# Keys transposed on VectorE instead of TensorE, with the block store later in the queue, and the first three weight slots staged in fp32 with the mixer constants early

## The diff under test

The keys are no longer transposed by TensorE. VectorE transposes each head's scaled keys in 32x32 blocks into `kT` (`key_blocks`, four instructions per pass) and then moves the blocks to their place in `kptm` (`key_rows`, sixteen copies of 32 partitions per pass), where norm steps stood before from pass 2 on; the norm steps come later, and the store of a finished block and the load of the next come behind one more ring load in SyncE's order. At the start, three weight units instead of two are staged in fp32, in buffers of their own and in larger pieces; the third is cast by ScalarE. The square sums of block 1 go through TensorE (eight matmuls) instead of VectorE and GpSimd. The small mixer constants are loaded in the first stage into the unused key tile, and the sums of the spatial weights are made during the first FFN's input product.

```diff
-    wf_d = dram_in("w_first", (2, 8, 128, 512))
+    wf_d = dram_in("w_first", (3, 4, 128, 1024))
...
+    kT = sb("kT", (128, 4, T), BF16)
+    cst = kT[:].rearrange("p h n -> p (h n)").bitcast(F32)
...
+    mtf, vbmf = mt[:].rearrange("p c n -> p (c n)").bitcast(F32), vbm[:].rearrange("p c n -> p (c n)").bitcast(F32)
+    first = [[EEf[:, 1024 * q:1024 * q + 1024] for q in range(4)],
+             [Gf[:, 1536 + 1024 * q:2560 + 1024 * q] for q in range(4)],
+             [mtf[:, 0:1024], mtf[:, 1024:2048], vbmf[:, 0:1024], vbmf[:, 1024:2048]]]
...
-    H1f = H[1][:].rearrange("p c n -> p (c n)").bitcast(F32)
-    u_st, walr_st, wal_st = H1f[:, 0:128], H1f[:, 128:384], H1f[:, 384:896]
-    ws_parts = [H[1][:].rearrange("p c n -> p (c n)")[:, 2048:3072], H[1][:].rearrange("p c n -> p (c n)")[:, 3072:4096],
-                EE[:, 0:1024]]
-    wst = EEf[:, 0:1024]
-    wm = EEf[:, 1024:2048]
+    u_st, walr_st, wal_st = cst[:, 0:128], cst[:, 128:384], cst[:, 384:896]
+    wm = tq[:].rearrange("p c n -> p (c n)")
+    ws_part = rs[:].bitcast(BF16)
...
-                if blk == 0:
-                    e.wait_ge(*S.at("w_cast", j, kc))
+                if blk == 0 and j == 0 and kc < 2:
+                    e.wait_ge(*S.at("w_cast", 0, "ab"[kc]))
+                elif blk == 0 and kc % 2 == 0:
+                    e.wait_ge(*S.at("w_cast", j, kc // 2))
...
-        def k_transposed(p, s):
-            b = bank("kt_mm", (p, s), ("kt", p, s))
-            e.wait_ge(*S.at("k_dec", p, 3))
-            if p == 0:
-                e.wait_ge(*S.at("ident"))
-            for h in range(4):
-                ins = e.transpose(ps[b][:].bitcast(BF16)[:, 128 * h:128 * h + 128], kp(h)[:, tok(s)], ident[:])
-            ins.then_inc(*S.up("kt_mm", p, s))
-
         def kv(p, s):
-            e.wait_ge(*S.at("kt", p, s))
+            e.wait_ge(*S.at("kt", p))
             for hp in range(2):
...
             scores(p, 0)
-            k_transposed(p, 0)
             scores(p, 1)
-            k_transposed(p, 1)
             tok_pair(p, hi, 1, ("vb0", "vb1"), "vb_mm", "vb")
-            k_transposed(p, 2)
             kv(p, 0)
             scores(p, 2)
-            k_transposed(p, 3)
             tok_pair(p, hi, 2, ("vb0", "vb1"), "vb_mm", "vb")
             kv(p, 1)
             scores(p, 3)
...
-        zb = bank("zero_mm", (), None)
-        for _ in range(8):
-            e.matmul(ps[zb][:], ring[:, 3, 0:128], ring[:, 3, 0:512])
         sums = bank("sum0", (), ("rstd0",))
+        for _ in range(12):
+            e.matmul(ps[sums][:], ring[:, 3, 0:128], ring[:, 3, 0:512])
         first_unit(0, 0)
         first_unit(1, 0)
+        b = bank("sum1", (), ("rstd1",))
+        for kc in range(8):
+            e.wait_ge(*S.at("sq1", kc))
+            ins = e.matmul(ps[b][:], ones_b[:], uT[:, kc, :], start=kc == 0, stop=kc == 7)
+        ins.then_inc(*S.up("sum1"))
         first_unit(0, 1)
         for blk, j in [(1, 1), (0, 2), (2, 0), (2, 1), (1, 2), (2, 2)]:
             in_unit(blk, j)
         for j in range(3, 11):
...
-        def k_copy(p, s):
-            e.wait_ge(*S.at("kt_mm", p, s))
-            e.copy(out=kptm[:, :, s, :], in_=ps[S.get("bank", "kt_mm", p, s)][:].bitcast(BF16)[:, 0:512].rearrange(
-                "p (h n) -> p h n", h=4)).then_inc(*S.up("kt", p, s))
...
+        def cast_piece(j, q):
+            e.wait_ge(*S.at(f"wf{j}{q}"))
+            e.copy(out=ring[:, j, 1024 * q:1024 * q + 1024], in_=first[j][q]).then_inc(*S.up("w_cast_s", j, q))
+            S.same(("w_cast", j, q), ("w_cast_s", j, q))
...
+        def square_1(c):
+            e.wait_ge(*S.at(f"x1{c // 2}", 1))
+            e.activation(out=uT[:, c, :], in_=X[1][:, c, :], func=AF.Square).then_inc(*S.up("sq1", c))
+
+        square_1(0)
+        square_1(1)
         silu_a(0, 0)
         silu_a(0, 1)
-        for c in range(3, 8):
-            square("F1A", 1, c, (f"xp1{c}",))
+        for c in range(2, 8):
+            square_1(c)
+        tables("exp")
+        e.wait_ge(*S.at("sum1"))
+        e.activation(out=rs0[1], in_=ps[S.get("bank", "sum1")][:], func=AF.Ln, bias=eps_c, scale=1.0 / D).then_inc(
+            *S.up("ln1"))
...
+        def key_blocks(p, h):
+
+            e.wait_ge(*S.at("k_dec", p, h))
+            e.transpose(out=kT[:, h, :], in_=kp(h)).then_inc(*S.up("k_blocks", p, h))
+
+        def key_rows(p, b):
+
+            for a in range(4):
+                if b == 0 and a == 0:
+                    e.wait_ge(*S.at("k_blocks", p, 3))
+                ins = e.tensor_copy(
+                    out=kptm[32 * b:32 * b + 32, :, :, 32 * a:32 * a + 32],
+                    in_=kT[32 * a:32 * a + 32, :, :].rearrange("p h (s t) -> p h s t", s=4)[:, :, :, 32 * b:32 * b + 32])
+            if b == 3:
+                ins.then_inc(*S.up("kt", p))
...
         e.wait_ge(*S.at("c_cols"))
+        for c in range(2):
+            raw_h(0, c, (f"x00{'ab'[c]}",))
+            e.wait_ge(*S.at(f"wf00{'ab'[c]}"))
+            e.tensor_copy(out=ring[:, 0, 512 * c:512 * c + 512], in_=first[0][0][:, 512 * c:512 * c + 512]).then_inc(
+                *S.up("w_cast", 0, "ab"[c]))
+        for q in range(1, 4):
+            raw_h(0, 2 * q, (f"x0{q}", 0))
+            raw_h(0, 2 * q + 1, (f"x0{q}", 0))
+            cast_piece(0, q)
         for c in range(8):
-            cast_piece(0, c)
-            raw_h(0, c, (f"xp0{c}",))
-        for c in range(8):
-            raw_h(1, c, (f"xp1{c}",))
+            raw_h(1, c, ("x1%d" % (c // 2), 1))
         e.wait_ge(*S.at("rstd0"))
         for c in range(2):
             in_scale(0, c)
         for c in range(2):
             in_gate(0, c)
-        for c in range(1, 8):
-            sq_add("F1A", 1, c)
-        sums_to_pool("F1A", 1, rs0[1])
-        for c in range(8):
-            cast_piece(1, c)
-        scale_from_pool("F1A", 1, rs0[1])
-        e.wait_ge(*S.at("rstd", "F1A", 1))
+        for q in range(4):
+            cast_piece(1, q)
+        e.wait_ge(*S.at("rstd1"))
         for c in range(2):
             in_scale(1, c)
         for c in range(2):
@@ -1207,11 +1233,6 @@
             in_gate(1, c)
         scale_from_pool("F1A", 2, rs0[2])
         e.wait_ge(*S.at("rstd", "F1A", 2))
-        for blk, j in [(0, 2), (2, 0), (2, 1), (1, 2), (2, 2)] + [(blk, j) for j in range(3, 11) for blk in range(3)]:
-            for c in (2 * j, 2 * j + 1):
-                in_scale(blk, c)
-                in_gate(blk, c)
...
                 e.wait_ge(*S.at("e2", p, h))
                 e.tensor_tensor(out=kp(h), in0=ps[S.get("bank", "k_mm", p, h)][:], in1=E2(h), op=ALU.mult).then_inc(
                     *S.up("k_dec", p, h))
-                if not early:
-                    step()
+                key_blocks(p, h)
             for h in range(4):
                 if p == 0:
                     chunk_decay(0, h)
                 e.wait_ge(*S.at("q_mm", p, h))
                 e.scalar_tensor_tensor(out=qo(h), in0=ps[S.get("bank", "q_mm", p, h)][:], scalar=QSCALE, in1=E1(h),
                                        op0=ALU.mult, op1=ALU.mult).then_inc(*S.up("q_dec", p, h))
-                if not early:
-                    step()
-            step(1 if early else 2)
+                key_rows(p, h)
+            step(1 if early else 4)
...
                 ln_stats(p, s)
-                step(2)
+                step(1 if early else 2)
                 ln_apply(p, s)
...
-        row_scale("F1A", 1)
         e.wait_ge(*S.at("in_b", 0, 3))
-        cast_load(2)
         cast_load(3)
+        convert(2, "in_b", 0, 3)
         row_scale("F1A", 2)
         for j in range(11):
+            cast_load(j + 4)
             convert(1, "in_b", 2, 2 * j + 1)
...
-        e.dma_start(out=cols[:], in_=cols_d).then_inc(*S.dma("c_cols"))
-        for c in range(8):
-            e.dma_start(out=X[0][:, c, :], in_=x_d[0, c // 2, :, (c % 2) * T:(c % 2) * T + T]).then_inc(
-                *S.dma(f"xp0{c}"))
-            e.dma_start(out=EEf[:, 512 * c:512 * c + 512], in_=wf_d[0, c]).then_inc(*S.dma(f"wf{c}", 0))
-        for c in range(8):
-            e.dma_start(out=X[1][:, c, :], in_=x_d[1, c // 2, :, (c % 2) * T:(c % 2) * T + T]).then_inc(
-                *S.dma(f"xp1{c}"))
-        load_x(2)
+        def load_first(j, q):
+            e.dma_start(out=first[j][q], in_=wf_d[j, q]).then_inc(*S.dma(f"wf{j}{q}"))
+
+        def load_pair(blk, q):
+            e.dma_start(out=X[blk][:, 2 * q:2 * q + 2, :].rearrange("p c n -> p (c n)"), in_=x_d[blk, q]).then_inc(
+                *S.dma(f"x{blk}{q}", blk))
+
+        for c in range(2):
+            e.dma_start(out=X[0][:, c, :], in_=x_d[0, 0, :, c * T:c * T + T]).then_inc(*S.dma(f"x00{'ab'[c]}"))
+            e.dma_start(out=first[0][0][:, 512 * c:512 * c + 512], in_=wf_d[0, 0, :, 512 * c:512 * c + 512]).then_inc(
+                *S.dma(f"wf00{'ab'[c]}"))
+        for q in range(1, 4):
+            load_pair(0, q)
+            load_first(0, q)
+        for q in range(4):
+            load_pair(1, q)
```

(139 more changed lines are left out.)

## The computation

```python
# layer (pre-RMSNorm, residual adds), x: (8, 8192, 1024) float32, D_FF = 2816
x = x + 0.5 * swiglu_1(rmsnorm(x))
h = rmsnorm(x); z = h @ W_in          # u, v | q, k, v, r, a_lr | gates gA, gB
#  branch A: u * (tril(W_s) v + b_s) in 128-token chunks, 8 groups, v layer-normed
#  branch B: gated linear attention, 4 heads, key dim 128, value dim 256:
def _gla_mixer(q, k, v, r, a_lr, w_alpha, b_alpha, head_g):
    log_a = jax.nn.log_sigmoid((a_lr @ w_alpha + b_alpha).astype(f32)) / B_GATE_TAU
    ...
    scores = jnp.einsum('bhnik,bhnjk->bhnij', q_in, k_in)      # masked, times v
    k_st = kh * jnp.exp(b_last[:, :, :, None, :] - bcum)
    def step(state, xs):
        qn, kn, vn, dn = xs
        o = jnp.einsum('bhik,bhkv->bhiv', qn, state)
        state = dn[..., None] * state + jnp.einsum('bhjk,bhjv->bhkv', kn, vn)
        return state, o
    ...
x = x + (sigmoid(gA) * yA + sigmoid(gB) * yB) @ W_o
x = x + 0.5 * swiglu_2(rmsnorm(x))
out = rmsnorm_final(x)
```

## Baseline

| what | value |
|---|---|
| three measured runs | 7043.35, 6595.81, 6109.88 us |
| profiled execution, its own time | 6109.79 us |
| its span on the slowest core | 6108.1 us (cores 6089.7 to 6108.1) |
| busy: TensorE, VectorE, ScalarE, GpSimd | 99%, 47%, 28%, 5% |
| TensorE's busy time from 0 to 62 us | 43.3 us at a mean granted clock of 0.92 |
| the same from 1067 to 5380 us | 4289 us of 4313, clock 1.00 |
| TensorE waiting for VectorE's gated outputs (L1117), whole span | 4.1 us in 2 waits |
| DMA, whole span | 1001 MB, mean 164 GB/s |

### Profiler output for the unedited kernel

One profiled execution on the slowest core, in us unless ns is written; L12 is line 12 of the kernel. 1 busy time (PEld: TensorE's weight loads), 2 busy tenths in 40 slices (PEclk: granted clock), 3 DMA queues, 4 the chain that ended last, 5 costly groups with the idle time before them and its releaser, 6 DMA issues.

```text
span 6108.1 us, 87087 instructions; the slowest of 8 cores (6089.7 to 6108.1 us)
## 1 busy us (share of the span) xinstructions
PE 6026.3 (99%) x29283; PEld 2809.4 (46%) x29872; DVE 2851.3 (47%) x4796; ACT 1684.5 (28%) x2784; POOL 316.1 (5%) x376
## 2 busy tenths in 40 slices
PE   8999999999999999999999999999999999999999
PEld 3444444444444444444444444444444444444444
DVE  5466454452534526345263453634536344363543
ACT  2134241231412314133141321413223132231321
POOL 0010000000000000000000000000000000000000
PEclk9999999999999999999999999999999999999999
DMA  8998864454545445454454544545445454445444
GB/s 196 160 173 180 182 189 145 168 170 145 180 152 172 159 147 178 155 171 159 148 182 155 170 156 147 182 153 171 153 153 175 158 178 146 158 162 169 163 145 152
DMA packets 163129, 1001.40 MB, mean 164 GB/s; under 512 B 18136, under 2 KB 20440, under 8 KB 72592
## 3 DMA queue, kind: packets, MB, share of 16 engines
q1 hardware_dynamic: 152512, 927.52, 45.0%
q0 software_dynamic: 8064, 53.48, 6.7%
q10 hardware_dynamic: 2128, 14.80, 0.7%
HBM read 998.23 MB, written 89.24 MB: 178 GB/s over the span
## 4 chain that ended last, share of the span: by engine, by line
PE 95%; DMA 1%; DVE 1%; issue 1%; ACT 0%; SPq 0%; POOL 0%; DVEq 0%; ACTq 0%; POOLq 0%
PE ps L285 54%; PE ps L545 18%; PE ps L398 7%; PE ps L521 4%; PE ps L499 4%; PE ps L493 3%; PE ps L434 2%; PE ps L334 1%; PE ps L389 0%; PE ps L411 0%; PE ps L412 0%; PE ps L475 0%; DMA sb_ring<-s_mw 0%; DMA sb_ring<-s_f2i 0%; PE ps L379 0%
## 5 line engine op out<-in xcount | busy, mean ns | idle before, releaser
L285 PE MATMUL ps<-sb_h,sb_ring 128*128 128x512 bf16 x15091 | 3386.1, 379 | 26.5 <-DMA sb_ring<-s_f2i 5.1
L285 PEld LDWEIGHTS ps<-sb_h,sb_ring 128*128 128x128 bf16 x15424 | 1498.7, 98 | 1775.8 <-issue 25.0
L545 PE MATMUL ps<-sb_Bt,sb_ring 128*128 128x512 bf16 x4916 | 1086.8, 379 | 5.4 <-issue 0.2
L1073 DVE TENSOR_TENSOR sb_Bt<-ps,sb_ta 128x512 bf16<-128x512 f32 x638 | 440.4, 690 | 1298.6 <-PE ps L285 1298.5
L764 ACT ACTIVATE sb_ta<-ps 128x512 f32<-128x512 f32 x638 | 381.0, 597 | 1945.9 <-PE ps L285 1945.9
L545 PEld LDWEIGHTS ps<-sb_Bt,sb_ring 128*128 128x128 bf16 x5016 | 488.4, 98 | 594.4 <-issue 9.1
L1067 DVE SCALAR_TENSOR_TENSOR sb_x<-ps,sb_x 128x512 f32<-128x512 f32 x356 | 245.3, 690 | 629.3 <-PE ps L545 504.5
L955 DVE TENSOR_TENSOR sb_acc<-sb_acc,sb_tq 128x512 f32<-128x512 f32 x437 | 301.0, 689 | 405.5 <-ACT sb_tq L660 403.6
L398 PE MATMUL ps<-sb_ring,sb_h 128*128 128x512 bf16 x1988 | 453.8, 380 | 7.7 <-DMA sb_ring<-s_mw 4.4
L660 ACT ACTIVATE sb_tq<-sb_x 128x512 f32<-128x512 f32 x437 | 261.0, 622 | 596.0 <-DVE sb_x L1067 431.5
L757 ACT ACTIVATE sb_ta<-ps,sb_small 128x512 f32<-128x512 f32 x256 | 175.8, 687 | 592.7 <-PE ps L285 465.8
(11 more groups left out here) (158 smaller groups left out, 3621.7 us busy)
## 6 DMA issues: line engine op xcount, KB each, us to landing
sb_ring<-s_mw SPq DMA_DIRECT2D x320, 1024.0 KB, 5.9
sb_ring<-s_f2i SPq DMA_DIRECT2D x176, 1024.0 KB, 5.5
sb_ring<-s_f1i SPq DMA_DIRECT2D x143, 1024.0 KB, 6.1
sb_ring<-s_f2o SPq DMA_DIRECT2D x128, 704.0 KB, 4.1
sb_ring<-s_f1o SPq DMA_DIRECT2D x104, 704.0 KB, 4.1
y<-sb_x SPq DMA_DIRECT2D x60, 512.0 KB, 4.5
sb_x<-x SPq DMA_DIRECT2D x56, 512.0 KB, 7.0
s_mw<-w_mix POOLq DMA_DIRECT2D x20, 1024.0 KB, 17.8
```

What stands on the lines that cost most here:

```text
L285: ins = e.matmul(out, W[:, kc, cs], rhs(kc), start=kc == 0, stop=kc == n - 1)
L545: ins = e.matmul(ps[b][:], W[:, kc, :], Bt[:, kc, :], start=kc == 0, stop=kc == NF - 1)
L1073: e.tensor_tensor(out=Bt[:, c, :], in0=ps[S.get("bank", "fb_mm", f, blk, c)][:], in1=ta[:, S.get("ta", "f", f, blk, c), :], op=ALU.mult).t ...
```

## Measured

Change in run time: +1.5%.

The changed kernel takes 1.0152 of the kernel before (95% interval 1.0123 to 1.0181), about 6200 us against 6110 us: 1.5% slower, where 6092 us was forecast. Runs in which a die was granted a lower clock are left out of every comparison here. The profiled execution took 6207.6 us, and its slowest core, core 0, spans 6206.0 us (core 7, the fastest, 6123.8).

The account below looks back on a forecast made before the run. TensorE, busy 99% of the span, was taken to bound the kernel. Transposes, start and passes 0 and 1 summed as 6109.8 - 14 - 11 + 7 = 6092 us, range 6068 to 6128.

Parts of the forecast that it names:

- Most of this replaces postponed norm steps: VectorE, 47% busy: most of the added 7.4 us per pass was said to take the place of postponed norm steps.
- The price of the new key work: VectorE, each pass: four transposes at 0.71 us and sixteen 32-partition copies at 0.285 us add 7.4 us.
- The rival: VectorE's strided copies at half rate: queries slip 3.4 us, TensorE waits about 2 us in 16 passes, about 6124 us.
- 14 us of transposes off TensorE: Four transposes ahead of the score products go in each of 64 128-token steps, 0.22 us a step, saving 14 us.
- 7 us more in passes 0 and 1: No norm step is given up there and TensorE already waits 4.1 us for the gated outputs: 7 us added.
- 11 us at the start: Net gain at the start from early staged weight slots: 11 of 12 us and 2 us for larger transfers, less 1.8 us.

## Looking back

### Why the prediction was wrong

**The main cause.** The block store and the block load, moved behind the load of `u1`, meet the round trip of the head scales through device memory. That alone, in the kernel before, gives 6200.9 us (one run) against 6107.6 to 6132.5 in five runs, median 6108.3: about as much as the whole change, 1.015. The scales took 13.8 us instead of 7.4 in the pass looked at, and VectorE, which took them up 0.2 us after their landing before, now stood still for 4.0 us, and for 2.3 us just before, when ScalarE was held up by the first leg. Its order holds the spatial gating behind them, so PSUM banks came free late and TensorE waited: on core 0 40 us in 13 waits for the banks, and 23 us more in the two projections. This is the step that failed: the prediction had the store's move in front of it and gave it no term; it asked which engine does less, not what else is in the DMA when the store and the load run. The move is four ring loads long (the store stood ahead of `r0` and stands behind `u1`), and the measured 6200 us lie far above the 6092 us that the other terms gave.

**"Most of this replaces postponed norm steps": the second step that failed.** The prediction took VectorE's new key work as free by this. The final norm ended 35.4 us into the pass instead of 22.3, and the store waits for it. With the store left in its old place, this held up SyncE's queue and made the mixer's ring loads late, and TensorE waited 45 us in 13 waits on core 3: the keys alone took 1.0077 of the kernel before. So either place of the store costs: in the old one it stands in the queue and waits, in the new one it runs into the round trip. In between, behind the ring load of `r1`, it does neither, and the kernel with the keys alone took 6095.2 us (one run) against 6106.1 to 6119.4 in four.

**The price of the new key work: right.** Four transposes at 711 ns and sixteen copies at 284 ns are 7.4 us in a pass, the figure forecast, and the last query tile came 2 us ahead of its need. The rival, copies at half that rate and queries late in every pass, did not occur. That VectorE's own busy time made the kernel slow is ruled out: with the store between the ring loads of `r1` and `u0` and the weight conversions as before, the changed kernel has all of this work and takes 0.9961. On the Trainium skill's page "VectorE: DVE Perf Modes", section "The three transpose paths", VectorE's transpose works in 32x32 blocks only, and its section "Rules for kernel authors" advises TensorE for a 128x128 one when the result may go to PSUM; the change pays for the missing step with the sixteen copies, and this case's runs show that it pays here, where VectorE has time and TensorE has none.

**14 us of transposes off TensorE: right in what was removed, but much of it was given back.** In passes 3 to 14, with the keys on VectorE and the store in between, a pass on core 0 took 376.33 us instead of 376.70; the mean of the eight cores fell by 0.55 us. Four groups of 0.22 us are 0.88; short waits for the gated outputs, 5.8 us in 13 waits on core 0, take 0.45 of it. With the start of the change added, the mean pass took 376.67 us instead of 376.80, so only 1.6 us came in these twelve passes and not 10.6; what takes the rest there stays open. The prediction had waits for the gated outputs in passes 0 and 1 only.

**7 us more in passes 0 and 1: did not come where it was put.** The prediction added it because TensorE waited 4.1 us for the gated outputs there before. In the changed kernel these waits were 3.0 us on core 0. Pass 0 did grow, by 8.4 us, but through waits for the mixer's ring loads.

**11 us at the start: right in size, but cancelled by conversions that had no term.** The waits of 6.8 and 2.5 us for the weight slots did vanish; one of 2.6 us for a VectorE tile stands where the first was. But two conversions of mixer weights were given out ahead of the stage, and each later one behind and no longer ahead of a ring load; on core 0 conversions then took a median of 47.7 us to land instead of 22.6, and TensorE waited 13.7 us for the output weights. Pass 0 began 5.0 us later in the mean of the cores; in the kernel with the store alone put back, which has the same start, it began 0.6 us earlier. With number and order of the conversions as they were, it began at 365.1 to 370.2 us instead of 374.1 to 382.5, 10.1 us earlier in the mean.

**The sum.** With both side effects out of the way the kernel took 6087.0 to 6088.6 us, near the 6092 us forecast. That is in part luck: the transposes gave much less than 14 us, and the 7 us were not needed. Passes 0 to 2 gave 4.9 us and the time behind pass 14 3.9 us, for most of which the prediction had no term.

**What the clock added.** A pass on core 0 grew by 6.9 us, and the four recurrent waits (banks, two projections, attention outputs), 70.2 us in 13 passes, less the 0.9 us saved, are 4.5 of them. A part of the rest is the clock. The granted clock of TensorE on core 0 around the waits (stretch, us, TensorE busy, clock, DMA share, GB/s):

```profile
2820.00:2824.00 4.00, 3.77 (x22) 1.00 0.93 393
2824.00:2834.00 10.00, 5.26 (x23) 1.00 0.30 107
2834.00:2842.00 8.00, 7.05 (x26) 0.79 0.00 0
2842.00:2850.00 8.00, 7.95 (x37) 1.00 0.68 258
```

TensorE stood still for 2.7, 2.3 and 0.9 us between 2823 and 2835 us, and for part of the next 8 us it was granted the lower of its two levels, 1.2 instead of 2.4 GHz: (1 - 0.79) x 8 = 1.7 us more. By the Trainium skill's page "TensorE: Matmul & The Clock Gate", section "What's actually happening", the clock has just these two states and the lower one follows idleness; the trace agrees, with 0.79 as the mean of a stretch that has both.

**Where the step should have been taken from the profile before.** The two timeline rows of the round trip and the first instruction that uses the scales (landing at 2775.5, use at 2775.7) show that this chain has no slack although it waits for nothing; a table of waits doesn't list it, since nothing waited there yet.

### What to carry to other kernels

When a transfer changes its place in an in-order queue, look at both sides: what stands behind it while it waits for its producer, and which small, urgent transfer is in flight when it runs. A chain with no wait in the profile can have no slack either; compare the landing with the first use before anything is put beside it. And work moved to an idle engine is not free if it takes the place of a step that another queue waits for: here 13 us of delay in each pass on an engine busy less than half the time cost the busiest one 45 us in all, until one transfer was issued two ring loads later.

### What the runs showed that was not expected

A transfer of 8 KB and the 1 MB spread behind it, issued by ScalarE, took 13.8 us instead of 7.4 when the block load and three ring loads, issued by SyncE from 2801 us on, ran beside them. By the Trainium skill's page "DMA: Bandwidth & Descriptors", section "Issuing engines are not separate DMA queues", transfers of all issuing engines run on the same 16 DMA engines and interleave; the landing of 8.8 us instead of 4.8 agrees. The collision is not equally strong everywhere: in the changed kernel's trace the spread took a median of 8.5 us on core 0 (span 6206.0 us) and 5.8 us on core 7 (span 6123.8 us), of one program on equal sizes. Why core 7 was spared stays open; it was not tried.

A block transpose of 128x512 in bf16 took 711 ns on VectorE, the same as one in fp32 (707 ns), while copies of 32x512 bf16 in runs of 32 elements took 284 ns, as fast as contiguous ones (285 ns).
